# A hybrid decoder layer on eight cores: compression stages spread between projections and convolution, first loads of later weights issued at the convolution, and smaller start-up fills

## The chip, the cores and the metric

The kernel runs on all 8 NeuronCores of one Trainium2 chip, each core on one element of the batch, with no traffic between the cores. The metric is the device time of one execution in microseconds (us), that of the slowest core.

## What is computed

One layer with three sub-layers, each with an RMS norm ahead and behind and a residual sum. Per core the input is 4096 rows of 1024 numbers. The first sub-layer projects with `w_in` and mixes in two ways, by a short gated convolution and by attention with three branches (compressed keys, selected blocks, sliding window):

```python
u = rmsnorm(h, norm_mix_pre)
proj = u @ w_in   # B gate | C gate | conv input | q | k_cmp | v_cmp | k_slc | v_slc | k_win | v_win | gates
y_conv = bg * conv3(cg * xin, conv_w)
# compress(): blocks of 32 rows of k_cmp (and of v_cmp), one every 16 rows, flattened to 2048 numbers
k_cmp = rope(silu((blocks_k + pe) @ w1_kc) @ w2_kc);  v_cmp = silu((blocks_v + pe) @ w1_vc) @ w2_vc
# per 128 queries: softmax over k_cmp; the 16 best blocks of 64 by its weights; softmax over those; window of 512
y_att = gate0 * o_cmp + gate1 * o_slc + gate2 * o_win
h = h + rmsnorm(concat(rmsnorm(y_conv), rmsnorm(y_att)) @ w_out)
h = h + rmsnorm(cross_attention(rmsnorm(h), rmsnorm(mem)) @ w_o_x)      # 4 heads, 256 memory rows
h = h + rmsnorm((silu(g) * up) @ w_down)                                # g, up = rmsnorm(h) @ w_gate_up
```

## The kernel before

The 4096 rows are worked in 8 chunks of 512 (`c` = 0 to 7). The work is a list of small stages, and one list sets the order on every engine: `merged` places the attention stages of chunk c evenly, by the weights in `add(weight, stage)`, between time c and c + 1. The cross attention and the feed-forward network of the chunk before, and the stages for the memory rows, are placed over them. Each engine walks through the sorted list and issues its part of each stage in order, waiting on semaphores where it must. A stage that stands early in the list is early on all engines.

The attention stages of a chunk, as the profile's lines show them on TensorE:

- `unit` and `turn` (L500): norm and transposition of x into `UT`.
- `proj` (L526): eight column blocks, 8 matmuls of 128 x 512 each: kc and vc (raw compressed keys and values), k1 and k2, qa1 and qa2, qb1 and qb2. `rope` rotates the last three pairs on VectorE (`RT`, `RO`), and SyncE moves the result to `KE`, `KW` and `QS` by DMA. The third rotation waits until the first one's moves have landed.
- `hid` (L541): the hidden layer of the compression, 16 matmuls of 64 columns for each of (kv, hc), with a tanh on ScalarE (`HTH`) and two operations on VectorE (`HU`, then `HTK` or `HTV`). In chunk 0 a stage `hb` (L512) computes its bias first.
- `vg` (L553, L557): values and gates, four times. `ck` (L566) and `cv` (L577) finish the compressed keys and values.
- `cproj` (L588): 12 blocks for the convolution, three (u = 0, 1, 2) for each of four ct. ScalarE copies the first to `XIN`, VectorE multiplies, applies the three taps and writes `Y`. `csum` (L599) sums its squares.
- `score` and `value` (L627, L649): the three attention branches.

Results of these stages take turns in two pairs of PSUM banks, `pss` and `pso` (`front`): a stage waits until the one that had its bank was read.

Weights pass through two rings of buffers of [128, 2048] bf16, half a megabyte each. Ring A (`WA`, three buffers) holds what the attention stages use, 15 pieces per chunk: kc+vc, k, qa, qb, four w1 of `hid`, v, and six of the convolution (two blocks each). Ring B (`WB`, five buffers) holds the rest. The load for the n-th piece is issued by GpSimd (POOL) behind the last use of the piece three (five) before:

```python
for use in slot_ends.get(n, ()):
    pool_load(name, slot_order[name].index(use) + len(W[name].bufs))
    pool_reload(name, slot_order[name].index(use) + len(W[name].bufs))
```

`pool_load` (L1029) reads float32 weights and casts them. In chunk 1 each A piece is cast a second time and then written back as bf16 by SyncE (`sp_keep`, L1189, `kept_a`), and a buffer is not loaded again before that write has landed. Later chunks reload the bf16 copy (`pool_reload`, L1042). POOL issues the five first B loads at the stage `proj` 0 k1, two one-hot key tiles at `proj` 0 qb1 (L1135), and SyncE loads the memory rows `MM` (L1213), `gpost` (L1151) and the residual rows `H` (L1145) behind the first and third rotation of chunk 0. POOL also computes the roots of the norms, in the same order.

VectorE begins with fills of whole tiles (`VX`, `VW`, `QS`, `VV` among them). Only column 256 of `VX` and column 64 of `VV` and `VW` need the ones; the rest is written later.

## Time and profile before

| what | us |
|---|---|
| median of 3 runs | 3301.6 |
| lowest and highest run | 3018.83, 3336.71 |
| the profiled execution | 3017.05 |
| its span on the slowest core (core 2) | 3016.0 |
| spans of the 8 cores | 2990.6 to 3016.0 |
| TensorE busy | 2587.6 (86%) |
| VectorE, ScalarE, POOL busy | 1454.4, 1446.2, 789.6 |
| moved by DMA | 371.39 MB |

The profile is of one execution, on the slowest core; times in it count from the start of the span. "Busy" of TensorE is counted from modelled ends of pipelined matmuls. A row's idle time names what ended it. The DMA share is the mean busy share of the core's 16 DMA engines, and can read a little over 1. Chunk c's moved stages stand at 36 to 129 us (chunk 0), 233 to 358 (1), 525 to 623 (2), 844 to 945 (3) and so on, to 2288 to 2387 (7).

### The profile page before, as it was taken

The page shows a single profiled execution, that of the slowest core. Times are in us where ns is not written, and L with a number is a line of the kernel's source. Part 1 is how long each engine was busy: PE and PEld are TensorE (multiplying, and loading weights), DVE is VectorE, ACT ScalarE, POOL GpSimd, SP SyncE. Part 2 cuts the span into 40 slices and gives each one's busy share as a digit, 9 for nine tenths or more (in the row PEclk, how much of TensorE's full clock was granted, in tenths as well). Part 3 has the DMA queues.
Part 4 walks back from the last instruction along what each step waited for, and adds up shares of the span by engine and source line. Part 5 has one row for each costly group of instructions (what it writes and reads, how often), then busy time and mean ns, then how long its engine had stood idle before and what let it go on. Part 6 is the DMA issues. An engine that isn't in the chain of part 4 may idle for free.

```text
span 3016.0 us, 50888 instructions; the slowest of 8 cores (2990.6 to 3016.0 us)
## 1 busy us (share of the span) xinstructions
PE 2587.6 (86%) x17285; PEld 1324.8 (44%) x17600; DVE 1454.4 (48%) x3185; ACT 1446.2 (48%) x3020; POOL 789.6 (26%) x1906
## 2 busy tenths in 40 slices
PE   3665898988899888998899888998889988899687
PEld 1343434434453354544544355543545434543333
DVE  5554555445655446544464534554346542343443
ACT  1251355136622684147822588236982259931321
POOL 2231142134312423133222422123122241112121
PEclk8767869998999899998999899998999979999899
DMA  8737838953253314523154321543115331135233
GB/s 156 145 67 184 200 72 180 245 151 133 84 184 116 112 64 141 177 93 119 57 181 145 112 79 50 193 133 112 64 43 175 112 119 57 43 102 171 91 133 132
DMA packets 113711, 371.39 MB, mean 123 GB/s; under 512 B 16688, under 2 KB 25392, under 8 KB 113328
## 3 DMA queue, kind: packets, MB, share of 16 engines
q0 software_dynamic: 73600, 261.51, 31.1%
q1 hardware_dynamic: 39856, 106.62, 10.2%
q8 instruction: 143, 2.34, 0.3%
q14 instruction: 112, 0.92, 0.1%
HBM read 356.40 MB, written 48.76 MB: 134 GB/s over the span
## 4 chain that ended last, share of the span: by engine, by line
PE 66%; ACT 12%; DVE 7%; issue 6%; DMA 5%; POOL 3%; SPq 1%; DVEq 0%; POOLq 0%; ACTq 0%; another core or an unknown queue 0%
PE psb L695 27%; PE psb L760 10%; PE pss L627 9%; ACT P L919 7%; PE pso L649 5%; ACT junk L818 3%; PE pss L588 3%; PE pso L588 3%; DMA WA<-wa 2%; PE pss L526 2%; PE pso L526 2%; DVE TH L1463 1%; PE psb L500 1%; POOL RS L1047 1%; POOL P L1093 1%
## 5 line engine op out<-in xcount | busy, mean ns | idle before, releaser
L919 ACT ACTIVATE P<-pss 128x512 bf16<-128x512 f32 (+1 forms) x1728 | 870.4, 530 | 374.1 <-PE pss L627 350.7
L695 PE MATMUL psb<-UTBF,WB 128*128 128x512 bf16 x3238 | 798.9, 385 | 30.8 <-DVE AT L1492 16.3
L695 PEld LDWEIGHTS psb<-UTBF,WB 128*128 128x128 bf16 x3328 | 313.7, 99 | 357.8 <-DVE AT L1492 18.8
L627 PE MATMUL pss<-QS,KE 128*128 128x512 bf16 (+3 forms) x1063 | 395.7, 376 | 77.2 <-ACT P L919 63.6
L649 PEld LDWEIGHTS pso<-VV,P 128*128 128x128 bf16 x4224 | 274.2, 99 | 190.0 <-POOL P L1093 17.8
L760 PE MATMUL psb<-WB,AT 128*128 128x512 bf16 x1354 | 352.9, 392 | 5.2 <-issue 2.7
L649 PE MATMUL pso<-VV,P 128*128 128x65 bf16 x4224 | 321.2, 196 | 22.6 <-POOL P L1093 9.3
L1042 POOL DMA_DIRECT2D WB<-kept_b x322 | 182.1, 566 | 601.2 <-PE psb L695 462.4
L955 ACT ACTIVATE TH<-psb 128x512 f32<-128x512 f32 x176 | 104.7, 595 | 361.3 <-PE psb L695 360.5
L1093 POOL TENSOR_SCALAR_AFFINE_SELECT P<-P 128x128 bf16<-128x128 bf16 x512 | 165.0, 331 | 392.8 <-ACT P L919 385.2
L1463 DVE SCALAR_TENSOR_TENSOR TH<-psb,RS,gpost_s 128x512 f32<-128x512 f32 x160 | 119.5, 747 | 293.8 <-POOL RS L1047 273.3
L1488 DVE SCALAR_TENSOR_TENSOR TH<-TH,psb 128x512 f32<-128x512 f32 x176 | 120.5, 685 | 222.0 <-ACT TH L955 221.9
L627 PEld LDWEIGHTS pss<-QS,KE 128*128 128x128 bf16 x1152 | 113.9, 99 | 189.9 <-ACT P L919 121.4
L760 PEld LDWEIGHTS psb<-WB,AT 128*128 128x128 bf16 x1408 | 123.8, 100 | 137.9 <-issue 27.9
L627 PE MATMUL pss<-QS,KW 64*128 64x128 bf16 (+1 forms) x480 | 165.8, 349 | 21.3 <-ACT P L919 20.1
L818 ACT ACTIVATE junk<-psb 128x512 bf16<-128x512 f32 x192 | 114.7, 597 | 138.4 <-PE psb L760 70.6
L1492 DVE SCALAR_TENSOR_TENSOR AT<-psb,TH 128x512 bf16<-128x512 f32 x176 | 121.2, 689 | 94.0 <-PE psb L695 92.6
L1405 DVE RECIPROCAL den<-pso 128x4 f32<-128x4 f32 x128 | 22.9, 179 | 270.0 <-PE pso L649 269.6
L649 PE MATMUL pso<-VW,P 128*128 128x65 bf16 x1200 | 129.6, 212 | 24.4 <-POOL P L1093 20.9
L695 PE MATMUL psb<-WB,UTBF 128*128 128x512 bf16 x491 | 144.2, 388 | 4.5 <-DVE TH L1463 1.3
L1047 POOL TENSOR_TENSOR RS<-SUMS,POWER 128x1 f32<-128x1 f32 x226 | 131.5, 582 | 18.8
L1465 DVE TENSOR_TENSOR H<-H,TH 128x512 f32<-128x512 f32 x192 | 133.2, 694 | 6.6
(197 smaller groups left out, 3292.2 us busy)
## 6 DMA issues: line engine op xcount, KB each, us to landing
WB<-kept_b POOLq DMA_DIRECT2D x322, 512.0 KB, 3.9
WA<-kept_a POOLq DMA_DIRECT2D x90, 512.0 KB, 4.4
WB<-wb POOLq DMA_DIRECT2D x46, 512.0 KB, 8.5
kept_b<-WB SPq DMA_DIRECT2D x46, 512.0 KB, 8.5
XT<-x SPq DMA_DIRECT2D x32, 512.0 KB, 5.4
H<-x SPq DMA_DIRECT2D x32, 512.0 KB, 4.5
out<-H SPq DMA_DIRECT2D x32, 512.0 KB, 2.9
WA<-wa POOLq DMA_DIRECT2D x30, 512.0 KB, 9.7
```

What stands on the lines that cost most here:

```text
L588: ins = pe.matmul(ps[:, :], w3[:, k, (n % 2) * 128:(n % 2 + 1) * 128], UT[:, k, :], start=(k == 0), stop=(k == 7))
L627: ins = pe.matmul(ps[:, qs], lhsT, rhs, start=True, stop=True).then_inc(*ev.up("pe_score", "s", br, c, h, j))
L649: ins = pe.matmul(po[:, tt * n:(tt + 1) * n], pt[:, tt * 128:(tt + 1) * 128], v, start=(first and tt == lo), stop=(end and tt == hi - 1), ...
L695: ins = pe.matmul(ps[:, :], lhsT_of(k), rhs_of(k), start=(k == 0), stop=(k == 7), skip_group_check=True)
L760: ins = pe.matmul(ps[:, :], AT[:, 4 * u + k, tt * 128:(tt + 1) * 128], w3[:, k, :], start=(u == 0 and k == 0), stop=(u == 5 and k == nk - ...
L818: act.activation(out=junk[:, 0:n], in_=src, func=AF.Square, accum_out=SUMS[:, col:col + 1]).then_inc(*ev.up("act_square", "sumsq", *t))
L919: act.activation(out=pt[:, qs], in_=SC.of("s", br, c, h, j)[:, qs], func=AF.Exp, scale=0.125)._wait_ge(*ev.at("s", br, c, h, j)).then_inc( ...
L1042: pool.dma_start(out=buf[:, :], in_=kept_d[array][row]).then_inc(*ev.up("kept_w%s_slot%d" % (name, n % len(W[name].bufs)), "w", *use, by=16))
L1047: pool.tensor_tensor(RS[:, col:col + 1], SUMS[:, col:col + 1], POWER[:, 0:1], ALU.pow)._wait_ge(*ev.at("mean", *t)).then_inc(*ev.up("pool_ ...
L1093: ins = pool.affine_select(out=pt[:, d:d + 128], in_=pt[:, d:d + 128], pattern=[[1, 128]], compare_op=ALU.is_ge, fill=zero, base=0, channe ...
L1463: ins = dve.scalar_tensor_tensor(out=post[:, :], in0=src_of(hf), scalar=RS[:, col:col + 1], in1=gpost[:, hs], op0=ALU.mult, op1=ALU.mult)
L1465: dve.tensor_tensor(H[:, tt, hs], H[:, tt, hs], post[:, :], ALU.add)._wait_ge(*ev.at("post", i, c, tt, hf)).then_inc(*ev.up("dve_res", "re ...
```

## The change

The four `hid` stages of a chunk no longer follow one another. The first stands behind `proj` qa2 and its rotation, the second behind `proj` qb2 and its rotation, the third behind ct 0 and the fourth behind ct 1 of the convolution; `cv` moves behind ct 2. The order of pieces in ring A changes with them. Because `HTH` and `HU` are now in use during the convolution, they no longer share memory with its tiles. The five first B loads and the memory rows are issued at the first stage of the convolution of chunk 0, the one-hot tiles at its third ct, `gpost` and `H` behind the sums. VectorE fills only the columns of ones, and `QS` not at all.

```diff
+    def hidden(kv, hc):
+        if c == 0:
+            add(1.0, "hb", kv, hc)
+        add(2.0, "hid", c, kv, hc)
+
     for blk in ("kc", "vc", "k1", "k2", "qa1", "qa2", "qb1", "qb2"):
         add(2.0, "proj", c, blk)
         if blk in ("k2", "qa2", "qb2"):
             add(0.0, "rope", c, ("k2", "qa2", "qb2").index(blk))
-    for kv in range(2):
-        for hc in range(2):
-            if c == 0:
-                add(1.0, "hb", kv, hc)
-            add(2.0, "hid", c, kv, hc)
+        if blk in ("qa2", "qb2"):
+            hidden(0, ("qa2", "qb2").index(blk))
     for tt in range(4):
         add(1.5, "vg", c, tt)
         if tt == 0:
             add(0.5, "ck", c)
-        if tt == 1:
-            add(0.5, "cv", c)
     for ct in range(4):
         for u in range(3):
             add(2.0, "cproj", c, ct, u)
+        if ct < 2:
+            hidden(1, ct)
+        if ct == 2:
+            add(0.5, "cv", c)
     add(2.0, "csum", c)
...
+        HTH = sb("HTH", [128, 64], F32); HU = sb("HU", [128, 64], F32)
...
-            HTH = sb("HTH", [128, 64], F32, st_r); HU = sb("HU", [128, 64], F32, st_r); KR = sb("KR", [128, 64], F32, st_r)
+            KR = sb("KR", [128, 64], F32, st_r)
...
-                elif stage == "proj" and a == [0, "k1"]:
+                elif stage == "cproj" and a == [0, 0, 0]:
                     for i in range(NB):
                         pool_load("B", i)
-                elif stage == "proj" and a == [0, "qb1"]:
+                elif stage == "cproj" and a == [0, 2, 0]:
                     for dst in (KE[0][64:128, :], KE[1][0:64, :]):
                         pool.dma_start(out=dst, in_=ewide_d).then_inc(*ev.up("one_hot", "one_hot", by=16))
...
                     sp_rope(*a)
-                    if a == [0, 0]:
-                        for t in range(2):
-                            sp.dma_start(out=MM[:, t, :], in_=mem_d[t * 128:(t + 1) * 128, :]).then_inc(*ev.up("mem%d" % t, "mem", t, by=16))
-                    if a == [0, 2]:
-                        sp_gpost(0, 0)
-                        for tt in range(4):
-                            sp_h(0, tt)
+                elif stage == "cproj" and a == [0, 0, 0]:
+                    for t in range(2):
+                        sp.dma_start(out=MM[:, t, :], in_=mem_d[t * 128:(t + 1) * 128, :]).then_inc(*ev.up("mem%d" % t, "mem", t, by=16))
+                elif stage == "csum" and a == [0]:
+                    sp_gpost(0, 0)
+                    for tt in range(4):
+                        sp_h(0, tt)
...
-            dve.memset(VX[:], 1.0)
+            dve.memset(VX[:, :, :, 256:257], 1.0)
...
-            dve.memset(VW[:], 1.0)
-            dve.memset(QS[:], 0.0)
-            dve.memset(VV[:], 1.0).then_inc(*ev.up("dve_filled", "filled"))
+            dve.memset(VW[:, :, :, 64:65], 1.0)
+            dve.memset(VV[:, :, :, 64:65], 1.0).then_inc(*ev.up("dve_filled", "filled"))
```

TensorE in chunk 0, from block qa1 on. L526 is `proj`, L512 `hb`, L541 `hid`, L553 `vg`; the numbers behind names are buffers. Before:

```order
L526 MATMUL pss0<-UT,WA2 128x512 x8
L526 MATMUL pso0<-UT,WA2 128x512 x8
L526 MATMUL pss1<-UT,WA0 128x512 x8
L526 MATMUL pso1<-UT,WA0 128x512 x8
L512 MATMUL pss0<-PES,WA1 128x1 x16
L541 MATMUL pss1<-KC0,WA1 128x64 x16
L512 MATMUL pss0<-PES,WA2 128x1 x16
L541 MATMUL pso0<-KC0,WA2 128x64 x16
L512 MATMUL pss1<-PES,WA0 128x1 x16
L541 MATMUL pss0<-KC1,WA0 128x64 x16
L512 MATMUL pss1<-PES,WA1 128x1 x16
L541 MATMUL pso1<-KC1,WA1 128x64 x16
```

Of the changed kernel the same place, where L532, L518, L547 and L559 are those lines:

```order
L532 MATMUL pss0<-UT,WA2 128x512 x8
L532 MATMUL pso0<-UT,WA2 128x512 x8
L518 MATMUL pss1<-PES,WA0 128x1 x16
L547 MATMUL pss0<-KC0,WA0 128x64 x16
L532 MATMUL pss1<-UT,WA1 128x512 x8
L532 MATMUL pso1<-UT,WA1 128x512 x8
L518 MATMUL pss0<-PES,WA2 128x1 x16
L547 MATMUL pso0<-KC0,WA2 128x64 x16
L559 MATMUL pss1<-WA0,UT 128x256 x8
```

Each of the first two `hid` now has two projection blocks ahead of it, and `vg` follows the second; the first `hid` takes bank `pss0`, which the first of these rows had.

The changed kernel's TensorE at the convolution of chunk 0 (L594 is `cproj`), where before the twelve blocks followed one another:

```order
L594 MATMUL pss0<-UT,WA1 128x512 x8
L594 MATMUL pso1<-UT,WA1 128x512 x8
L594 MATMUL pss1<-UT,WA2 128x512 x8
L518 MATMUL pss0<-PES,WA0 128x1 x16
L547 MATMUL pss1<-KC1,WA0 128x64 x16
L594 MATMUL pso0<-UT,WA2 128x512 x8
L594 MATMUL pss0<-UT,WA1 128x512 x8
L594 MATMUL pso1<-UT,WA1 128x512 x8
L518 MATMUL pss1<-PES,WA2 128x1 x16
L547 MATMUL pso0<-KC1,WA2 128x64 x16
```

The third and fourth `hid` now stand behind three blocks each.

POOL's queue in chunk 0, from the first load behind a use on. Before (L1029 is a casting load, L1135 the one-hot tiles, L1123 the gates, L1046 and L1047 a root):

```order
L1029 DMA WA<-wa 128x2048
L1029 DMA WB<-wm 128x2048 x5
L1029 DMA WA<-wa 128x2048 x2
L1135 DMA KE<-ewide 64x4096 x2
L1029 DMA WA<-wa 128x2048 x5
L1046 TENSOR_SCALAR SUMS<-SUMS 128x1
L1047 TENSOR_TENSOR RS<-SUMS,POWER 128x1
```

In the changed kernel:

```order
L1035 DMA WA<-wa 128x2048 x7
L1129 TENSOR_SCALAR GT<-GT 128x96
L1035 DMA WB<-wm 128x2048 x5
L1035 DMA WA<-wa 128x2048
L1052 TENSOR_SCALAR SUMS<-SUMS 128x1
L1053 TENSOR_TENSOR RS<-SUMS,POWER 128x1
L1035 DMA WA<-wa 128x2048 x2
```

Seven A loads now go ahead of the five B loads, where one did; behind the five comes the A load for the convolution's third piece.

## Rows read from the trace of the kernel before

**Rows 1.** The page's shares of the chain that ended last, by engine.

```profile
PE 66%; ACT 12%; DVE 7%; issue 6%; DMA 5%; POOL 3%; SPq 1%; DVEq 0%; POOLq 0%; ACTq 0%; another core or an unknown queue 0%
```

**Rows 2.** The list of cores: span and mean granted clock, the slowest core.

```profile
core 2: 3016.0 us, clock 0.918
```

**Rows 3.** Stretches: length, busy time per engine (count), clock, DMA share, GB/s.

```profile
core 2: us, PE busy (x) PEld busy (x) DVE busy (x) ACT busy (x) POOL busy (x), PEclk, DMA share, GB/s
36.00:50.00 14.00, 13.21 (x47) 5.19 (x46) 3.84 (x7) 2.37 (x4) 4.01 (x8) 1.00 0.40 73
50.00:73.00 23.00, 3.61 (x16) 1.49 (x16) 7.22 (x12) 0.00 (x0) 1.96 (x4) 0.69 1.04 201
73.00:93.00 20.00, 10.01 (x128) 8.93 (x128) 2.03 (x8) 2.19 (x12) 2.12 (x4) 0.50 1.05 195
93.00:129.00 36.00, 28.25 (x197) 15.53 (x200) 21.03 (x42) 8.80 (x25) 6.28 (x12) 0.95 0.91 185
233.00:260.00 27.00, 26.89 (x135) 13.00 (x136) 16.26 (x26) 9.55 (x23) 5.47 (x13) 1.00 0.61 178
260.00:302.00 42.00, 7.95 (x65) 6.92 (x63) 11.42 (x22) 2.48 (x7) 7.74 (x16) 0.54 0.90 185
302.00:358.00 56.00, 50.96 (x294) 26.97 (x300) 25.68 (x60) 17.86 (x39) 7.20 (x14) 0.89 0.97 219
843.00:945.00 102.00, 101.43 (x558) 52.58 (x567) 49.87 (x96) 19.17 (x43) 16.70 (x32) 1.00 0.54 171
2287.00:2387.00 100.00, 99.45 (x550) 51.71 (x558) 50.68 (x98) 19.73 (x44) 14.59 (x28) 1.00 0.49 158
```

**Rows 4.** TensorE's waits over the span: total us, times, longest.

```profile
PE pss L512 <- DMA WA<-wa: 27.6, 3, 19.7
...
PE pss L541 <- DMA WA<-wa: 17.1, 1, 17.1
PE pso L541 <- DMA WA<-wa: 16.2, 2, 8.9
...
PE pso L541 <- DMA WA<-kept_a: 5.6, 1, 5.6
```

**Rows 5.** POOL in order of time, chunk 0: start, us, what.

```profile
43.54 2.67 POOL L1029 DMA_DIRECT2D WB<-wm  x5
46.35 0.53 POOL L1029 DMA_DIRECT2D WA<-wa  x1
```

**Rows 6.** DMA, us to landing: issued at 46, 240.5, 266.5 us; last the whole span.

```profile
WA<-wa POOLq DMA_DIRECT2D x1, 512.0 KB, 26.8
...
WA<-wa POOLq DMA_DIRECT2D x1, 512.0 KB, 6.3
...
kept_a<-WA SPq DMA_DIRECT2D x1, 512.0 KB, 12.9
...
WA<-wa POOLq DMA_DIRECT2D x30, 512.0 KB, 9.7
```

**Rows 7.** VectorE in order of time: the third rotation's first operation in chunk 0.

```profile
64.06 0.69 DVE L1309 TENSOR_TENSOR RT<-pss,COS 128x512 f32<-128x512 f32 x1 [10.53 <-DMA KW<-RO]
```

**Rows 8.** All engines in order of time: POOL's first loads, last fill, first unit.

```profile
2.31 1.61 POOL L1029 DMA_DIRECT2D WA<-wa  x3
...
13.30 3.52 DVE L1513 MEMSET VV<- 128x4160 bf16 x1 [0.81 <-issue]
14.57 1.28 ACT L818 ACT_TABLE_LOAD   x1 [14.57 <-DMA gcols_s<-gcols]
...
18.06 0.75 DVE L1246 TENSOR_SCALAR UA<-XT,RS 128x1024 bf16<-128x1024 f32 x1 [1.23 <-POOL RS L1047]
```

**Rows 9.** The page's DMA queues: packets, MB, share; q1 is SyncE's.

```profile
q1 hardware_dynamic: 39856, 106.62, 10.2%
```

**Rows 10.** Waits between 233 and 358 us, of all engines.

```profile
POOL WA L1029 <- DMA kept_a<-WA: 47.0, 5, 13.5
```

**Rows 11.** TensorE in order of time: the convolution's sums of chunk 0.

```profile
128.57 0.54 PE L599 MATMUL pss<-ones,YSQ 128*128 128x1 bf16 x16 [2.86 <-ACT YSQ L906]
```

## The prediction

> **What bounds the kernel now.** I read the views in this order. The chain of waits says which engine the end hangs on: TensorE for 66% of the span, and a transfer, VectorE or ScalarE for the rest [rows 1]. Next comes the slowest core, 3016.0 us at a mean granted clock of 0.918 [rows 2]. Then the stretches that hold the moved stages, chunk by chunk, since a share of the whole span says nothing of them [rows 3]. In chunk 0 TensorE works 55.1 of the 93 us from the first projection to the convolution sums (13.21 + 3.61 + 10.01 + 28.25), and stands still for 38. In chunk 1 it works 85.8 of 125 us and stands for 39, nearly all of it between 260 and 302, where it works 7.95 of 42 us. In chunks 3 and 7 the same stages take 102 and 100 us with 0.6 us of idle time each; chunks 4 to 6 read alike. So only the first three chunks can give anything: 38 + 39 + the 5.6 us wait of chunk 2, some 83 us in all.
>
> Who ends these waits: the weights in the A ring. In chunk 0 the first compression matmuls (L512) wait 27.6 us for them, 19.7 at once. In chunk 1 those of L541 wait 17.1 + 16.2 us, in chunk 2 5.6 us [rows 4]. The DMA share beside it matters more than the wait itself. In chunk 0 it is 1.04 and 1.05 over 50 to 93 us, then 0.91. In chunk 1 it is 0.90 and 0.97 from 260 on [rows 3]. These stalls are not late issues alone, they are a full transfer system, and a transfer that is only moved still has to be made.
>
> **Chunk 0, before the convolution.** POOL issues five B loads at 43.5 us, and the A load behind them at 46.4 us lands 26.8 us later; an A load with little beside it (near 240.5 us) lands in 6.3 us [rows 5, 6]. The third rotation on VectorE starts only at 64.1 us, after 10.5 us of waiting for the keys' moves [rows 7]. With the burst gone from here I build the stage afresh. The loads of w1 and of qb go out behind the first two pairs of blocks, just ahead of the burst's place and at 46.4 us; each lands within some 6 us, and TensorE no longer waits for weights. What is late next is a bank: the first `hid` takes the bank that rotation 1 reads, free at about 52 us. (All times of the new order here are estimates.) So it runs to 54.5, qb to 58, the second `hid` to 60.5, and rotation 2 (six operations of 0.69 us or a little less [rows 7]) ends near 61.5. The four `vg` then stand at 61 to 66 us, where they stand from 93 on, and two `hid` pairs with their `hb` (10.01 / 4 = 2.5 us each [rows 3]) are still owed. That is 32 us won at this point, less 5 owed.
>
> **Chunk 0, the convolution.** Now the five B loads and the two memory loads stand here, ahead of the A loads for conv 2 onward on POOL's queue. The first XIN copy waits for rotation 2's sixteen moves, until about 72 us, and conv 0, 1 and the third `hid` run to some 79 us. Then conv 2 is behind one A load, five B loads and two memory loads. At 3.2 us per load (five plus one in 26.8 us with SP's traffic between [rows 6] gives at most 4.4; I take 3.2, for the burst alone) it lands at about 92. TensorE waits some 13 us, and the remaining w1, conv 3, 4 and 5 come one slot after the other to 106 or 108. The sums come 5 us behind the last block, near 114 to 118.
> A second way to the same number is to add up the transfers. The work in 36 to 129 us is 14 x 0.40 + 23 x 1.04 + 20 x 1.05 + 36 x 0.91 = 83 us of all DMA engines [rows 3]. The change takes only H and gpost out of it, five transfers of half a megabyte. SP's queue moved 106.62 MB in 10.2% of the span [rows 9], 1.5 us each, so 8 us. Some 75 us are left. With some 10 us unused while the projections run, that is 36 + 75 + 10 = 121, less the two loads for the next chunk that end behind (6 us): 115. The sums start at 128.6 now [rows 11]. **Chunk 0: 13.5 us less**, between 2 and 20. At most this could be the whole 38 us, but the transfers exclude that.
>
> The Trainium skill ("DMA: Bandwidth & Descriptors", Queues, rings and completion order) says that each DMA engine takes descriptors of one ring in ring order and takes turns between rings packet by packet. By that the burst is passed by SP's moves and not by POOL's own later loads, and the 13 us wait for conv 2 stands; were POOL's loads served evenly it would be some 8 us shorter and the sum 2988. The trace agrees with the rule: the load behind the burst took 26.8 us against 6.3.
>
> **Chunk 1.** Here each A buffer must be kept (written back) before it is loaded again, and POOL stands 47.0 us in its order for those [rows 10]. One such write, issued at 266.7 us, takes 12.9 us under load [rows 6]. The change doesn't touch this cycle: fifteen loads through three buffers, each with its write. The loads up to the second `hid` come when they come now (that one near 270 us), and the next load, now `v` in place of the third w1, can't go out before about 280. So `vg` starts near 289 in place of 302 us. From there on 56 us of TensorE work follow in place of 52, and eight A buffers in place of six. With a cycle of about 20 us (a load 9.7 in the median [rows 6], the use 2, the write 8 of those 12.9 where less runs beside it, an estimate) three buffers give one in 6.7 us: 53 us, just under TensorE's 56, so one or two waits of 2 to 6 us come back at conv 2 or w1. That is -13 + 4 + 5: **chunk 1: 4 us less**. The bounds are 15 less (nothing comes back) and 8 more (a cycle of 24 us: 64 us where 53 stood). The transfers say the same: 27 x 0.61 + 42 x 0.90 + 56 x 0.97 = 109 us of work in 125 [rows 3], with 10 of the 16 spare us in the projections, which stay as they are.
>
> **Chunk 2 and after.** The wait of 5.6 us falls to the loads' new spacing. Four w1 loads no longer follow one another, and each has a projection or two convolution blocks ahead of it: **4 us less**, between 0 and 7. In chunks 3 to 7 TensorE has no idle time to win, and the moved matmuls are the same ones. **0**, with 5 either way for a bank or a queue that waits where none did.
>
> **The fills.** VectorE's start-up fills end at 16.8 us, and its next work, the first `unit` at 18.06 us, waits for POOL behind ScalarE, which waits for gcols to land until 14.57 and loads its table [rows 8]. So 8 to 9 us of fills are hidden under that transfer: **0**. If that cover went, the cost would be the 1.2 us in between.
> The Trainium skill ("SBUF — State Buffer", SBUF: two separate sides) warns that a VectorE operation in a two-port mode locks GpSimd out of writing descriptors, so that fills would hold the first weight loads back and their removal would give up to 8 us, a sum of 2988. The rows speak against it here: POOL issued three loads in 1.61 us [rows 8], under the VX fill, 0.54 us each, no more than the 0.53 of the load at 46.4 us with no fill beside it [rows 5].
>
> **The sum.** 13.5 + 4 + 4 = 21.5 us. The profiled execution took 3017.05 us, 1.05 around its span. 3017 - 21.5 = 2996 us, 0.7% less. That execution is close to the lowest of the three runs (3018.83) and 284.5 us under their median; the sum is for an execution like it. On the median the same share would make 3278.
>
> **Rivals.** *A: slower.* The mechanism is the B burst at the start of the convolution together with the write-back cycle of chunk 1: the convolution's weights stand behind it while nothing else is there for TensorE. It decides when a load takes over 5 us there in place of 3.2. From the burst on twelve loads and the memory transfers then last over 60 us, and eat the 27 us won ahead; with chunk 1's 8 us and a new 3 us wait in later chunks the time is 3028. For it speaks the median of 9.7 us from issue to landing [rows 6]; against it, that such transfers overlap, so their spacing is less. Chance 0.14.
> *B: the gain is given back.* DMA is the limit from 50 us on in both kernels; only H and gpost leave. Then chunk 0 gives 5, chunk 1 and 2 together 3: 3009. For it speaks the share of 1.04; against it the 38 us idle of TensorE, part of which is order and not load. Chance 0.20.
> *C: more than forecast.* All waits of chunk 1 and 2 go (39 + 5.6), because spread loads leave each write its time, and chunk 0 gives 20: 2952, over 2%. Chance 0.05. Half of it, 2975, has 0.10.
> *D: the fills count.* If VectorE's 8 us of fills hold back POOL's first three loads, whose issue the same microseconds show [rows 8], all of chunk 0 starts up to 8 us earlier: 3017 - 21.5 - 8 = 2988, chance 0.04, inside the range. (This is the rule on the two-port mode above.)
> The forecast has the rest, 0.47.
>
> **How the numbers follow.** The forecast's own bounds are 3017 - (20 + 15 + 7 + 5) = 2970 and 3017 - 2 + 8 + 0 + 5 = 3028. Both ends at once are unlikely, but 3028 is also rival A. So 2969 to 3028 leaves out C's 0.05 and the tail of A. Faster by over 2% (under 2957) 0.05; within 2%, about what a measurement of this kernel can tell from no change, 0.92; slower by over 2% needs 60 us, which no wait here adds up to: 0.03.
>
> **What would show it.** In the new profile: no PE wait of over 5 us before the first `vg` of chunk 0, and that `vg` at 61 to 66 us. One wait of 10 to 16 us at the convolution's second ct (L594) for an A load, then sums near 115. In chunk 1 a `vg` near 289 and POOL still over 35 us behind kept_a, with new waits at L594. In chunks 3 to 7 the same 99 to 102 us. Wrong would be the forecast if conv 2 doesn't wait (then C), if the sums of chunk 0 come after 127 (then A), or if chunks 3 to 7 move by over 2 us each.

## The result and the profile after

The changed kernel takes 3041.0 us in the median of six runs, the kernel before on the same chip 3022.2 us. The ratio is 1.0062, with a 95% interval of 1.0046 to 1.0078: 19 us more, where 21.5 less were forecast. (Single executions of either kernel take 300 us more, 3355.84 and 3336.71 at the most; the ratios leave them out.) By a bound of 2% this counts as no difference, but it lies outside the stated range of 2969 to 3028 us, and the sign is the opposite of the forecast one. The profiled execution took 3040.17 us. The shares of its chain answer to [rows 1]: TensorE has three points less, transfers two more.

```profile
PE 63%; ACT 11%; DVE 8%; DMA 7%; issue 7%; POOL 3%; SPq 1%; DVEq 0%; POOLq 0%; ACTq 0%; another core or an unknown queue 0%
```

The list of cores has the slowest at the clock it had before (0.917 to 0.918 in [rows 2]), so the longer time is not due to a lower mean clock.

```profile
core 6: 3039.1 us, clock 0.917
```

The cores take 3010.2 to 3039.1 us, 29 us apart in one execution, more than the whole effect. So a stretch is worth something only as a median over all eight cores. This table is worked out from the starts of a few instructions in each core's trace: the first `vg`, the first matmul of the convolution sums, the first projection of a chunk, and the last matmul (median, and lowest to highest core where it matters):

| us, median of 8 cores | before | after | difference |
|---|---|---|---|
| start to first `vg` of chunk 0 | 90.0 | 62.0 | -28.0 |
| start to the convolution sums of chunk 0 | 127.4 (124 to 129) | 129.8 (126 to 132) | +2.4 |
| from there to the first projection of chunk 1 | 104.9 (96 to 105) | 97.1 (97 to 105) | -7.8 |
| first projection to first `vg`, chunk 1 | 66.7 | 45.1 | -21.6 |
| first projection to sums, chunk 1 | 121.6 (120 to 124) | 134.2 (131 to 137) | +12.6 |
| from there to chunk 2 | 166.7 | 165.7 | -1.0 |
| first projection to sums, chunk 2 | 95.1 (93 to 97) | 97.6 (96 to 100) | +2.5 |
| from there to the first projection of chunk 7 | 1664.3 | 1670.2 | +5.9 |
| from there to the end of the last matmul | 711.4 | 713.0 | +1.6 |

Without the two rows on `vg`, which lie inside others, the differences add up to 16.2 us. The `vg` come earlier, by 28 and 22 us, and the sums, which the stages behind wait for, come later. The third and the eighth row lie behind the moved stages; what is known of them stands in the last section.

The stretches of the slowest core, with the columns of [rows 3], show both places.

```profile
core 6: us, PE busy (x) PEld busy (x) DVE busy (x) ACT busy (x) POOL busy (x), PEclk, DMA share, GB/s
35.00:68.00 33.00, 28.39 (x196) 16.18 (x200) 13.16 (x29) 5.28 (x21) 3.26 (x6) 0.90 0.70 126
68.00:108.00 40.00, 10.39 (x63) 5.46 (x63) 5.27 (x11) 4.86 (x13) 6.93 (x14) 0.67 0.99 199
108.00:132.00 24.00, 19.67 (x121) 10.00 (x122) 15.57 (x29) 3.67 (x9) 4.01 (x7) 0.90 0.81 135
237.00:282.00 45.00, 31.37 (x160) 16.03 (x161) 20.87 (x34) 11.26 (x26) 10.46 (x24) 0.86 0.64 161
282.00:309.00 27.00, 7.93 (x81) 6.21 (x81) 7.40 (x17) 2.62 (x11) 1.36 (x3) 0.53 0.70 130
309.00:374.00 65.00, 50.56 (x247) 24.29 (x249) 24.98 (x55) 16.03 (x30) 8.97 (x17) 0.87 0.96 231
2311.00:2410.00 99.00, 98.45 (x544) 51.16 (x553) 49.93 (x97) 19.31 (x44) 14.59 (x28) 1.00 0.51 159
```

The second row is chunk 0's new stall: TensorE works 10.4 of 40 us, and the transfers stand at 0.99. The fifth is chunk 1's: 7.9 of 27 us, and here the transfers stand at 0.70 only, so this one is not made by a full transfer system. The last row holds chunk 7's same stages. From the first projection to the sums they take 98.4 us on every core of both kernels.

TensorE's waits over the span answer to [rows 4]. The waits at the first compression matmuls are gone; in their place stand L594 (the convolution, chunk 0) and L572 (the compressed keys, chunk 1).

```profile
PE pss L594 <- DMA WA<-wa: 27.2, 3, 25.0
...
PE pss L572 <- DVE HTK L1341: 19.4, 3, 19.1
...
PE pss L547 <- DMA WA<-kept_a: 4.2, 1, 4.2
```

**Chunk 0 in order of time** (start, us, engine, what; `x5` is the number in a row). It is to be read beside [rows 5, 11].

```profile
62.80 1.03 PE L559 MATMUL pss<-WA,UT 128*128 128x256 bf16 x8 [0.93 <-DMA WA<-wa]
...
68.98 2.71 POOL L1035 DMA_DIRECT2D WB<-wm  x5
...
70.09 1.89 SPq L1157 DMA_DIRECT2D gpost_s<-gpost  x1
...
71.71 0.53 POOL L1035 DMA_DIRECT2D WA<-wa  x1
...
72.02 2.56 SPq L1151 DMA_DIRECT2D H<-x  x4
...
77.40 0.54 PE L518 MATMUL pss<-PES,WA 128*128 128x1 bf16 x16 [4.25 <-DMA WA<-wa]
...
107.77 3.57 PE L594 MATMUL pss<-UT,WA 128*128 128x512 bf16 x8 [25.04 <-DMA WA<-wa]
```

The first `vg` starts at 62.80, inside the 61 to 66 us forecast. Then gpost and H, which the change puts at the convolution sums, are issued at 70 to 75 us. SyncE runs its own program. It had nothing to wait for between its step at the convolution's start and the one at the sums, so it went through both at once, over 50 us before TensorE came to the sums on any core. The transfers, from issue to landing (KB, us), answer to [rows 6]:

```profile
WA<-wa POOLq DMA_DIRECT2D x1, 512.0 KB, 35.9
...
H<-x SPq DMA_DIRECT2D x4, 512.0 KB, 30.3
```

Conv 2 is the convolution's third piece of weights, for its fifth and sixth block. Its A load lands after 35.9 us, at 107.6, and not at 92.

**Chunk 1 in order of time:**

```profile
280.03 0.34 SPq L1157 DMA_DIRECT2D gpost_s<-gpost  x1
280.46 0.62 SPq L1195 DMA_DIRECT2D kept_a<-WA  x1
...
282.29 1.91 PE L559 MATMUL pss<-WA,UT 128*128 128x256 bf16 x8
...
296.89 0.62 POOL L1035 DMA_DIRECT2D WA<-wa  x1 [18.48 <-DMA kept_a<-WA]
...
297.86 0.56 POOL L1053 TENSOR_TENSOR RS<-SUMS,POWER 128x1 f32<-128x1 f32 x1
298.46 0.75 DVE L1252 TENSOR_SCALAR UB<-H,RS 128x1024 bf16<-128x1024 f32 x1 [15.98 <-POOL RS L1053]
...
303.48 0.37 PE L572 MATMUL pss<-HTK,W2K 128*128 128x64 bf16 x4 [19.07 <-DVE HTK L1341]
```

Read it from below. TensorE waits 19.07 us for HTK, a VectorE operation on 64 columns that stands behind a `unit` and the third rotation on VectorE. VectorE had waited 15.98 us for RS, the root of a norm that this `unit` needs, 0.56 us of work on POOL. POOL had waited 18.48 us, because the A load ahead of that root in its queue needs a buffer whose contents must first be written back. This load itself, issued at 296.89, isn't needed until the convolution. The write-back was issued at 280.46 and took 15.9 us; the one before it, issued at 269.69, took 3.2 us. On all eight cores this late write-back took 13.5 to 15.9 us, and POOL waited 16.1 to 18.5 us for it.

```profile
kept_a<-WA SPq DMA_DIRECT2D x1, 512.0 KB, 15.9
...
kept_a<-WA SPq DMA_DIRECT2D x1, 512.0 KB, 3.2
```

Why so late: the write-back of that piece of `qb` stands behind the load of gpost for chunk 1 on SyncE's queue, and that load waits for a VectorE operation. In the kernel before, the write-back stands ahead of it (266.67 and 268.22 us on core 2). POOL's sum of such waits, against 47.0 us in [rows 10], is

```profile
POOL WA L1035 <- DMA kept_a<-WA: 67.2, 5, 18.5
```

In chunk 2 TensorE waits for reloads at two places, 4.2 us at L547 (above) and 1.9 us here, where [rows 4] has one of 5.6 us:

```profile
PE pss L532 <- DMA WA<-kept_a: 1.9, 1, 1.9
```

**The start-up**, all engines in order of time, against [rows 8]:

```profile
2.30 1.61 POOL L1035 DMA_DIRECT2D WA<-wa  x3
...
5.25 0.11 DVE L1518 MEMSET VV<- 128x64 bf16 x1 [0.17 <-issue]
...
13.72 1.28 ACT L824 ACT_TABLE_LOAD   x1 [13.72 <-DMA gcols_s<-gcols]
...
17.21 0.75 DVE L1252 TENSOR_SCALAR UA<-XT,RS 128x1024 bf16<-128x1024 f32 x1 [11.85 <-POOL RS L1053]
```

VectorE's fills end 11.5 us earlier (5.4 in place of 16.8 us), and it now waits 11.85 us for POOL. The first `unit` comes 0.85 us earlier, because gcols landed 0.85 us earlier in this execution.

### The profile page after: what moved, and what is told of

It reads as the page before. It is cut to its first block, busy times and chain, and to the rows that moved or that the text cites. A ratio compares the mean times of both kernels' runs of the same rounds, so it can differ in the third digit from the quotient of the medians.

```text
span 3039.1 us, 50884 instructions; the slowest of 8 cores (3010.2 to 3039.1 us)
## 1 busy us (share of the span) xinstructions
PE 2599.6 (86%) x17282; PEld 1325.0 (44%) x17600; DVE 1444.3 (48%) x3184; ACT 1447.2 (48%) x3020; POOL 788.8 (26%) x1906
## 4 chain that ended last, share of the span: by engine, by line
PE 63%; ACT 11%; DVE 8%; DMA 7%; issue 7%; POOL 3%; SPq 1%; DVEq 0%; POOLq 0%; ACTq 0%; another core or an unknown queue 0%
PE psb L701 26%; PE psb L766 10%; PE pss L633 9%; ACT P L925 7%; PE pso L655 5%; ACT junk L824 3%; PE pss L594 2%; PE pso L594 2%; DMA WA<-wa 2%; PE pss L532 2%; PE pso L532 2%; DVE TH L1469 1%; DMA kept_a<-WA 1%; POOL RS L1053 1%; POOL P L1099 1%
## 5 line engine op out<-in xcount | busy, mean ns | idle before, releaser
L1494 DVE SCALAR_TENSOR_TENSOR TH<-TH,psb 128x512 f32<-128x512 f32 x176 | 120.5, 685 | 252.3 <-ACT TH L961 252.2
L633 PE MATMUL pss<-QS,KW 64*128 64x128 bf16 (+1 forms) x480 | 167.0, 352 | 20.8 <-ACT P L925 19.7
L655 PE MATMUL pso<-VW,P 128*128 128x65 bf16 x1200 | 130.1, 213 | 23.2 <-POOL P L1099 19.5
L1053 POOL TENSOR_TENSOR RS<-SUMS,POWER 128x1 f32<-128x1 f32 x226 | 131.0, 580 | 18.8
```

The costliest lines, as they stand in the source:

```text
L633: ins = pe.matmul(ps[:, qs], lhsT, rhs, start=True, stop=True).then_inc(*ev.up("pe_score", "s", br, c, h, j))
L655: ins = pe.matmul(po[:, tt * n:(tt + 1) * n], pt[:, tt * 128:(tt + 1) * 128], v, start=(first and tt == lo), stop=(end and tt == hi - 1), ...
L1053: pool.tensor_tensor(RS[:, col:col + 1], SUMS[:, col:col + 1], POWER[:, 0:1], ALU.pow)._wait_ge(*ev.at("mean", *t)).then_inc(*ev.up("pool_ ...
```

## The experiments

Ten more kernels were timed beside the kernel before. None leaves out or changes any of the computation. Line numbers shift by a few between them. Times of stretches are medians over the eight cores of one profiled execution; the ratio is over many executions. The three differences are taken against the kernel before (127.4, 121.6 and 95.1 us); "ratio, in us" is the ratio less one, times 3022.

| kernel | chunk 0 sums | chunk 1 | chunk 2 | sum of three | ratio (95%) | ratio, in us |
|---|---|---|---|---|---|---|
| after | +2.4 | +12.6 | +2.5 | +17.5 | 1.0062 (1.0046 to 1.0078) | +19 |
| e1_spread_chunk0 | +3.6 | +1.0 | -0.1 | +4.5 | 0.9992 (0.9975 to 1.001) | -2 |
| e2_hid_only | +3.1 | +13.6 | +3.0 | +19.7 | 1.006 (1.0035 to 1.0086) | +18 |
| e3_loads_only | +6.4 | +0.9 | +0.3 | +7.6 | 1.0018 (0.9992 to 1.0045) | +5 |
| e4_h_wait | -6.9 | +12.3 | +3.6 | +9.0 | 1.0031 (0.9992 to 1.0071) | +9 |
| e5_gpost_later | +3.8 | +1.9 | +3.9 | +9.6 | 1.0055 (1.0024 to 1.0085) | +17 |
| e6_root_first | +2.3 | +2.6 | +4.2 | +9.1 | 1.0027 (1.001 to 1.0044) | +8 |
| e7_chunk0_h_wait | -4.9 | +2.9 | +1.1 | -0.9 | 1.0001 (0.9958 to 1.0043) | 0 |
| e8_burst_late | -17.4 | -0.2 | +0.3 | -17.3 | 0.9934 (0.991 to 0.9959) | -20 |
| e9_late_old_order | -16.5 | -0.2 | -0.1 | -16.8 | 0.9942 (0.9922 to 0.9962) | -18 |
| e10_all_spread_fixed | -18.7 | +1.8 | +2.7 | -14.2 | 0.9943 (0.992 to 0.9966) | -17 |

The three stretches come within 3 us of the ratio in nine of the eleven. In e1 and e5 they miss it by 7 us (e5's interval, 7 to 26 us, holds the sum; e1's ends 1.5 us short of it), and why is not known.

**e1_spread_chunk0.** The compression stages are spread in chunk 0 alone; the chunks behind keep their old order.

```diff
-        if blk in ("qa2", "qb2"):
+        if c == 0 and blk in ("qa2", "qb2"):
             hidden(0, ("qa2", "qb2").index(blk))
+    for kv in range(2 if c else 0):
+        for hc in range(2):
+            hidden(kv, hc)
...
-        if ct < 2:
+        if c == 0 and ct < 2:
             hidden(1, ct)
...
```

> The changed kernel, but the four hid stages are spread in chunk 0 only; chunks 1 to 7 keep the order of before (hid one behind the other, cv behind the second vg). Theory: most of the loss is chunk 1 (121 to 124 us from its first projection to its convolution sums before, 133 to 137 now), because SyncE's write-back of the qb piece there stands behind the gpost load, and POOL's next load and the norm roots behind it wait for that write. Then chunk 1 is back at 121 to 125 us, chunk 0's sums stay at 126 to 132 us, and the ratio to before is 0.999 to 1.002. Rival: the loss comes from the loads moved to the convolution of chunk 0 (full transfer queues carried into chunk 1); then chunk 1 stays over 130 us and the ratio at 1.005 to 1.007.

Chunk 1 falls from 134.2 to 122.6 us and chunk 2 to 95.0, what they were before; chunk 0 stays at 131.0. So chunk 1's loss is made by its own order, and isn't handed on from chunk 0. TensorE's waits in chunk 1 are again of the kind of [rows 4], for weights at the first compression matmuls:

```profile
PE pss L552 <- DMA WA<-wa: 18.3, 1, 18.3
```

**e2_hid_only.** The changed kernel with the loads and the fills back at their old places: only the order of the compression stages is left of the change.

```diff
-                elif stage == "cproj" and a == [0, 0, 0]:
+                elif stage == "proj" and a == [0, "k1"]:
                     for i in range(NB):
                         pool_load("B", i)
...
```

> Only the order of the hid and cv stages is changed, in all chunks (with HTH and HU in memory of their own); first loads and fills are those of before. Theory (the order of chunk 1 costs): chunk 1 takes 132 to 137 us, ratio 1.003 to 1.006. Chunk 0 stays within 4 us of before (sums at 124 to 132 us), since its transfers are the limit and the B loads stand early again. Rival (the moved loads cost): chunk 1 is back at 121 to 125 us and the ratio at 1.000.

The order alone costs as much as the whole change: 1.006, with +13.6 us in chunk 1 and the same wait there. In chunk 0 the burst takes its toll at the projections instead (second row, 30 to 140 us).

```profile
PE pss L572 <- DVE HTK L1341: 18.8, 1, 18.8
...
PE pss L532 <- DMA WA<-wa: 20.1, 1, 20.1
```

**e3_loads_only.** The reverse: the kernel before, with only the B, one-hot, memory, gpost and H loads issued where the change has them.

```diff
-                elif stage == "proj" and a == [0, "k1"]:
+                elif stage == "cproj" and a == [0, 0, 0]:
                     for i in range(NB):
                         pool_load("B", i)
...
+                elif stage == "csum" and a == [0]:
+                    sp_gpost(0, 0)
+                    for tt in range(4):
+                        sp_h(0, tt)
```

> The kernel before with only the first loads moved as in the change (five B loads and the memory rows at the first stage of the convolution of chunk 0, one-hot tiles at its third ct, gpost and H behind the sums in SyncE's order); hid order and fills as before. Theory: chunk 0's vg starts near 66 us in place of 87 to 93, the A load for the convolution's fourth piece waits behind the burst, and the sums come at 120 to 126 us, 2 to 6 us earlier; chunk 1 stays at 121 to 125 us; ratio 0.997 to 1.000. Rival (the moved loads cost): ratio 1.004 or more.

The first `vg` comes at 75.9 (90.0 before), and the sums at 133.8, 6.4 us later than before: what the free projections win, the convolution more than gives back. That was not expected (120 to 126 us). The burst and SyncE's loads at the convolution cost there even with the old order. Its waits in 30 to 140 us at the convolution:

```profile
PE pss L588 <- DMA WA<-wa: 20.9, 2, 14.4
```

**e4_h_wait.** One line: SyncE waits for the sums of chunk 0 before it issues gpost and H.

```diff
                 elif stage == "csum" and a == [0]:
+                    sp.wait_ge(*ev.at("mm", "ysum", 0))
                     sp_gpost(0, 0)
```

> The changed kernel with one wait added on SyncE: gpost and H of chunk 0 are issued only when the matmuls of the convolution sums are done. Theory: in the changed kernel SyncE issued them at 70 to 75 us, as nothing made it wait, and these five transfers share the queue with the A load that TensorE waits 25 us for. With the wait that load lands 6 to 10 us earlier, the sums come at 118 to 126 us in place of 126 to 132, chunk 1 stays at 132 to 137 us, and the ratio to before is 1.002 to 1.005. Rival: the burst of B loads alone sets that landing; then the sums stay at 128 to 132 us and the ratio at 1.006.

Chunk 0's sums come at 120.5 instead of 129.8, 9.3 us earlier, and chunk 1 keeps its 133.9. The fifth block of the convolution (conv 2) in order of time:

```profile
95.26 3.57 PE L594 MATMUL pss<-UT,WA 128*128 128x512 bf16 x8 [13.30 <-DMA WA<-wa]
```

The wait at conv 2 is 13.3 us in place of 25.0; 13 was forecast, for a kernel in which gpost and H are out of the way. They are, once something holds them back. Over the cores the block starts at 97.3 us in place of 106.2 (medians).

**e5_gpost_later and e6_root_first** take chunk 1's chain apart at two joints. In e5 SyncE issues chunk 1's gpost later, so that the write-backs don't stand behind it. In e6 POOL does the norm's root first and then issues the A load.

```diff
+                elif stage == "vg" and a == [1, 1]:
+                    sp.wait_ge(*ev.at("bank_read", "out", 0, 0, 3, 1))
+                    sp_gpost(1, 0)
-                elif stage == "out" and a[2:] == [3, 1, 3]:
+                elif stage == "out" and a[2:] == [3, 1, 3] and a[:2] != [0, 0]:
```

```diff
                 for use in slot_ends.get(n, ()):
+                    if use == ("qb", 1):
+                        continue
...
                 if stage == "unit":
                     pool_unit(*a)
+                    if a == ["x", 0, 2]:
+                        pool_load("A", slot_order["A"].index(("qb", 1)) + NA)
```

> The changed kernel with one line moved on SyncE: in chunk 1 the gpost load for the second sub-layer, with its wait, stands behind the write-back of v (second vg) and no longer ahead of the write-back of the qb piece. Theory: in the changed kernel that write-back was issued at 280.5 us (10.8 us after the one ahead of it, because gpost waited for an operation of VectorE that waits for POOL), took 15.9 us beside the B burst, and POOL stood 18.5 us for it. Issued at once it lands before or early in the burst, POOL's wait for it falls to under 10 us, and chunk 1 takes 121 to 128 us in place of 131 to 137; ratio to before 1.001 to 1.004. Rival (the A cycle of load and write alone sets chunk 1): chunk 1 stays at 131 us or more, ratio 1.006.

> The changed kernel with one instruction of POOL moved: in chunk 1 the A load behind the qb piece, which waits for that piece's write-back, is issued behind the norm root of unit x 0 2 and not ahead of it. The late write-back stays. Theory: TensorE's 19 us wait at ck was not for a weight but for the root queued behind POOL's waiting load (root, unit and third rotation on VectorE, then the second hid's HTK, then ck). Then the wait at ck falls under 4 us; the load itself is needed only at the convolution, so part of the gain returns as waits there; chunk 1 takes 124 to 131 us, ratio 1.001 to 1.005. Rival (the missing weight is what counts): the wait moves to the next stages whole, chunk 1 stays at 131 to 137 us.

e5: two write-backs are issued at 262.25, ahead of the next B burst, and take 3.4 us where the late one took 15.9. HTK is waited for 3.0 us, and the chunk takes 123.5 us. POOL still stands up to 21.3 us for a later write-back, but the root that TensorE needs is now ahead of it. The rows are SyncE's issue in order of time, the transfer, and TensorE's wait.

```profile
262.25 1.04 SPq L1195 DMA_DIRECT2D kept_a<-WA  x2
...
kept_a<-WA SPq DMA_DIRECT2D x2, 512.0 KB, 3.4
...
PE pss L572 <- DVE HTK L1344: 3.0, 1, 3.0
```

e6: the same from the other end, with the late write-back left as it is; 124.2 us. Part of the wait moves to the convolution.

```profile
287.02 0.37 PE L572 MATMUL pss<-HTK,W2K 128*128 128x64 bf16 x4 [2.99 <-DVE HTK L1345]
...
305.50 3.57 PE L594 MATMUL pss<-UT,WA 128*128 128x512 bf16 x8 [11.95 <-DMA WA<-wa]
```

Either joint gives 10 to 11 us back. So both links are shown: the late write-back holds POOL, and it costs only because the root stands behind the load in the same queue. The ratio of e5 is no better than that of the changed kernel within its interval, and misses the 1.001 to 1.004 that were expected; that of e6 is 11 us better. So what is said of e5 rests on its stretches.

**e7_chunk0_h_wait.** e1 and e4 together.

> The changed kernel with hid spread in chunk 0 only and with SyncE's wait for the convolution sums ahead of gpost and H. Theory: both losses are gone and add up: sums of chunk 0 at 118 to 124 us (e4), chunk 1 at 120 to 125 us (e1), ratio 0.996 to 0.999. Rival (chunk 0's gain is given back behind the sums): the start of chunk 1's projections stays at 224 to 233 us and the ratio at 0.999 to 1.001.

Ratio 1.0001, with an interval of 13 us either way. Chunk 0's sums at 122.5 are 2 us behind e4's, chunk 1 (124.5) and chunk 2 (96.2) are 2 and 1 us above e1's. In this execution cores 4 to 7 had a lower mean clock (0.903 to 0.910, against 0.919 to 0.928 on cores 0 to 3); on cores 0 to 3 alone the sums come at 121.3 and chunk 1 takes 123.6. The ratio lies above the expected 0.996 to 0.999 and fits the rival, but it is not precise enough to tell this kernel from the one before.

**e8_burst_late.** e7, with the five B loads behind the last A load of the convolution, and the one-hot loads behind its sums. The first 60 us stay as the change has them.

```diff
                 elif stage == "csum":
                     pool_csum(*a)
+                    if a == [0]:
+                        for dst in (KE[0][64:128, :], KE[1][0:64, :]):
+                            pool.dma_start(out=dst, in_=ewide_d).then_inc(*ev.up("one_hot", "one_hot", by=16))
...
-                elif stage == "cproj" and a == [0, 0, 0]:
+                elif stage == "cproj" and a == [0, 2, 0]:
                     for i in range(NB):
                         pool_load("B", i)
...
```

> As e7, and the five B loads go out at the third ct of the convolution of chunk 0, behind its last A load, and the one-hot tiles behind the sums. Theory: what TensorE still waits for in e7 at the convolution's fourth and fifth block is the A load behind the burst. Now that load has only SyncE's memory rows beside it, no wait there is over 5 us, the sums come at 100 to 112 us, and the first kx (memory keys) waits up to 8 us for its B load; ratio 0.990 to 0.996. Rival (the transfers are the limit whatever their order): the waits go to kx or to the convolution's end in full, and the ratio equals that of e7 within 0.002.

3001.4 us, 0.9934 of the kernel before (0.991 to 0.9959): 20 us less. The sums of chunk 0 come at 110.0, 17 us earlier than before and 20 earlier than after. In order of time on one core, TensorE first, then POOL's issue of the burst:

```profile
87.63 1.89 PE L599 MATMUL pss<-UT,WA 128*128 128x512 bf16 x8
...
94.77 0.56 PE L523 MATMUL pss<-PES,WA 128*128 128x1 bf16 x16 [3.53 <-DMA WA<-wa]
...
113.34 0.54 PE L610 MATMUL pss<-ones,YSQ 128*128 128x1 bf16 x16 [2.85 <-ACT YSQ L917]
...
98.31 2.65 POOL L1040 DMA_DIRECT2D WB<-wm  x5
```

Conv 2, for which TensorE stood 25 us in the changed kernel, starts at 87.6 without a wait (L599), and the longest wait for weights is 3.5 us. Up to 230 us TensorE waits for no B weight on this core, so these, issued at 98 us, are still in time. The stretch behind the sums is about 1 us longer for it: 97.5 to 99.6 us on seven cores and 106.4 on one, where the kernel before has 96.4 to 97.7 or 104.8 to 105.2.

**e9_late_old_order** asks what the spread order has to do with it: the kernel before, its order and its fills, with e8's times of issue. **e10_all_spread_fixed** is e8 with the order spread in all chunks and both repairs, e5 and e6.

```diff
-                elif stage == "proj" and a == [0, "k1"]:
+                elif stage == "cproj" and a == [0, 2, 0]:
                     for i in range(NB):
                         pool_load("B", i)
...
+                elif stage == "csum" and a == [0]:
+                    sp.wait_ge(*ev.at("mm", "ysum", 0))
+                    sp_gpost(0, 0)
...
```

> The kernel before (hid stages one behind the other in all chunks, whole fills) with the late issue of e8: B loads at the third ct of the convolution of chunk 0, one-hot tiles behind the sums, gpost and H behind SyncE's wait for the sums. It asks whether the spread of hid earns anything of e8's 0.9934. Theory (the time of issue earns it, the order little): without the burst the A loads land in some 6 us each and four hid stages of 2.6 us run through three buffers with short waits; sums at 106 to 118 us, ratio 0.992 to 0.997. Rival (the spread is what makes it work): four w1 loads in a row cost waits of over 10 us in sum ahead of vg, the sums come at 118 to 126 us and the ratio is 0.997 to 1.000.

> e8 with hid spread in all chunks, as in the change, and with both repairs of chunk 1 (gpost of e5, root of e6). It asks whether the spread is worth anything in chunks 1 to 7 once nothing stands behind a waiting load. Theory: chunk 1 takes 116 to 124 us, like the old order or a few us less, chunk 2 takes 96 to 101 us in place of 94 to 97, the rest the same; ratio 0.992 to 0.996. Rival (the spread also pays in chunk 1 when its queues are mended): chunk 1 at 105 to 114 us and the ratio under 0.991.

With e8 these are the same within their intervals: 0.9934, 0.9942, 0.9943. In e9 the first `vg` comes at 76.0, 15 us later than in e8, and the sums at 110.9, 0.9 later. The old order's waits for weights are now short there (3.5 us at L512), and its long one is for a rotation (30 to 130 us); in chunk 1 (121.4 us) it keeps those of [rows 4]:

```profile
PE pss L541 <- DVE RT L1313: 9.9, 1, 9.9
```

e10 has chunk 1 at 123.4 us, against 121.4 in e9. Its waits there, with both repairs made, are smaller ones at more places:

```profile
PE pso L547 <- DMA WA<-wa: 11.9, 2, 6.3
...
PE psb L506 <- DVE UB L1260: 10.5, 2, 8.6
...
PE pss L572 <- DVE HTK L1349: 3.0, 1, 3.0
```

So spreading the stages earns 1 to 2 us up to the sums of chunk 0 (110.0 and 108.7 against 110.9), and nothing in chunks 1 and 2, even with its faults repaired. What earns is the moment at which the later weights, gpost and H are issued. How the 17 us divide between these loads was not tested with the old order; with the new one, moving the B burst alone takes the sums from 122.5 (e7) to 110.0 (e8).

## Why the prediction failed, step by step

**What bounds the kernel: half right.** The prediction said that the first three chunks' stalls are a full transfer system, and that "a transfer that is only moved still has to be made". e9 bears out the first half: what won 17 us is the order of transfers alone. But it need not be made before the sums. The forecast's second sum, 115 us by adding up the transfers, took that for granted, and e8 has its sums at 110.0 with the burst issued only at 88 to 98 us. For each transfer it was to be asked whether it stands ahead of one that TensorE needs.

**Chunk 0 to 80 us: right.** No wait of over 5 us before the first `vg`, which starts at 62.8 (61 to 66 forecast), and the third `hid` with its bias starts at 77.4 and ends at 79.9 (some 79 forecast). The fourth block of the convolution, which was to be done by then too, ends at 82.7.

**Chunk 0, the convolution: the step that failed first.** "The change takes only H and gpost out of it" was wrong: the diff puts them at the sums in the order of stages, but nothing makes SyncE wait there. They were issued at 70 to 75 us, into the burst. The stretches of the slowest core show it as work: 33 x 0.70 + 40 x 0.99 + 24 x 0.81 = 82 us of transfers from 35 to 132 us, where the forecast had some 75 and the kernel before 83. Nothing had left. By e4 this is 9.3 us of the sums. The second term mis-sized in this step is the start of the burst. Conv 2 was to have its weights at 92; with gpost and H gone its block starts at 97.3 (median), and the sums are at 120.5 where 127.4 - 13.5 = 113.9 was forecast. The 3.2 us per load hold: in e4's traces the five B loads and the A load behind them land 3.3 us apart. But the first of them lands only 11.8 us after its issue, with an A load and the two memory loads ahead of it or beside it, and this makes some 5 of the 6.6 us. From conv 2 to the sums it is 23.2 us, and 22 to 26 were forecast.

For the prediction the Trainium skill ("DMA: Bandwidth & Descriptors", Queues, rings and completion order) had given the turns that the DMA engines take between rings. The case agrees: with SyncE's five transfers beside them POOL's loads land 5.0 us apart, and in e4, with these held back, 3.3 us apart (medians), so that the matmuls of conv 2 start 8.9 us earlier (97.3 against 106.2). The rule was used for the order within POOL's queue, and not for what SyncE's queue would put beside it.

**Chunk 1: the term with the wrong sign, -4 against +12.6.** The `vg` was to start near 289 us, 56 behind the first projection, and starts 45 behind it (282.3 us on core 6); this part was better than forecast. The step that failed is "The change doesn't touch this cycle". It does: the `hid` that now stands between the projections moves the end of a slot past SyncE's gpost load and past POOL's norm root. The write-back came 10.8 us after the one before it and took 15.9 us, and POOL, which stood 67.2 us for write-backs in place of 47.0, held a 0.56 us operation that TensorE needed. The forecast priced this cycle as transfers; the stall has a DMA share of 0.70. Putting right either link gives 10.7 (e5) or 10.0 us (e6). The other 6 us are the sum's "-13 + 4 + 5": with both repairs (e10) the chunk takes 123.4, and 121.6 - 4 = 117.6 was forecast. There the `vg` comes 20.9 us earlier than before and the chunk ends 1.8 us later, so what comes back behind `vg` is not 5 us but all of the gain. That the same loads and write-backs must still pass is the likely reason; it was not tested.

**Chunk 2: -4 forecast, +2.5 measured.** The wait of 5.6 us became 4.2 + 1.9 and wasn't won. The five kernels with the old order in this chunk (e1, e3, e7, e8, e9) have 95.0 to 96.2 us, the six with the new one 97.6 to 99.3; so the new order costs 1 to 4 us here. Which wait holds the rest of it was not followed up.

**Chunks 3 to 7: right for the moved stages, not for the whole stretch.** In both kernels these stages take 100.6, 98.8, 99.3, 98.4 and 98.4 us (medians, chunks 3 to 7). But from the sums of chunk 2 to the last matmul the changed kernel is 7.5 us longer (5.9 + 1.6), where 5 either way were given. The 1.6 us stand in all other kernels too (712.9 to 713.1 against 711.4), so they belong to the one execution of the kernel before. The 5.9 us lie in stages that the change doesn't move, and their cause stays open.

**The fills: right.** They were hidden: with them 11.5 us shorter the first `unit` still waits for ScalarE's table load, and the first projection starts at 35.3 us, before at 34.6 (medians). The Trainium skill's warning ("SBUF — State Buffer", SBUF: two separate sides) that a two-port VectorE operation locks GpSimd doesn't show here: POOL issues its three loads in 1.61 us in both kernels, before with the VX fill beside the first two of them (row below), after with a shorter fill of `KC`. Whether a fill is such an operation the runs don't tell. The fills were not run alone, but e9 keeps them whole and is as fast as e8.

```profile
1.60 1.77 DVE L1507 MEMSET VX<- 128x2056 bf16 x1 [0.40 <-issue]
```

**The rivals.** *A (slower)* had the right sign, and its condition came true: six loads from 69.0 to 107.6 us are 6.4 us each, over its 5 (4.7 in e4, by medians). Its sign, sums after 127, came true as well (129.8). Its mechanism is half of what happened. The burst at the convolution is it; in chunk 1 it spoke of the cycle's transfers, and the stall was a queue. At 0.14, with its price of 3028 as the end of the range, it was too small in both: no rival had a small operation stuck behind a waiting load. *B (given back)* had chunk 0 give 5 us, and it gave none; e1, with the spread in chunk 0 alone, is at 0.9992. *C* didn't occur, and *D* is refuted by the start-up.

## What to carry to other kernels

A place in the order of stages is not a time. SyncE, which here only issues transfers, went on until a semaphore stopped it, over 50 us ahead of TensorE. So a load that is to come "at the sums" needs a wait there, and each load is to be placed by whether it goes ahead of one that is needed sooner. Moving matmuls ahead won 28 us at one mark and nothing at the end (e1: 0.9992); issuing the later weights behind the last load that the stage needs, and gpost and H behind its sums, won 17 us without moving one matmul (e9). When a stage moves, read the queues it is moved past, and look for a short operation that now stands behind a transfer's wait.

## What the runs showed that was not expected

The stretch from the sums of chunk 0 to the first projection of chunk 1 takes either about 97 us or about 105, core by core, and both in the same execution. In the kernel before, five of eight cores have the long value, after, two; the table's -7.8 us is that. The windows of a long core (0) and a short core (1) of the kernel before:

```profile
150.00:170.00 20.00, 20.00 (x108) 10.12 (x108) 10.94 (x44) 11.95 (x26) 7.12 (x23) 0.50 0.30 54
170.00:190.00 20.00, 16.21 (x130) 10.10 (x130) 7.87 (x27) 13.24 (x32) 8.58 (x28) 0.73 0.31 53
```

```profile
150.00:170.00 20.00, 19.70 (x139) 10.94 (x139) 15.01 (x63) 13.87 (x31) 8.14 (x27) 0.78 0.30 53
170.00:190.00 20.00, 15.84 (x151) 10.68 (x149) 9.08 (x31) 15.06 (x37) 9.98 (x32) 0.91 0.32 55
```

The granted clock stays at 0.50 (1.2 GHz) on the long core for some 20 us more, though TensorE is busy without a break up to 170 us, and 108 matmuls are done in place of 139. The last row of each shows the two at 0.73 and 0.91.

Over the profiled executions of all twelve kernels (without cores 4 to 7 of e7, whose clock was low) 44 cores have the long value and 48 the short one. What follows doesn't make up for it: from the sums of chunk 2 to the first projection of chunk 7 the short ones take 1668.3 us and the long ones 1668.9 (means, each uncertain by about 1 us), so nothing is given back. With the old order in chunk 0 (before, e3, e9) 17 of 24 cores are long, with the spread one 27 of 68. So the -7.8 us may be in part the change's doing; with one profiled execution per kernel this isn't shown. Why a core takes the one or the other was not tried.
